# The last gate of a two-block transformer kernel goes in two parts around its projection, and several seam and attention steps move by a unit

### What is the reference?

```python
# block 1
x = x + mixed @ w_out[l]                          # mixed: three kinds of heads; six head
                                                  # outputs go through diff_subln first
x = x + memory_cross_attention(rms_norm(x, g_cross[l]), rms_norm(mem, g_mem[l]),
                               w_cq[l], w_ckv[l], w_co[l])
x = x + conv_glu_ffn(rms_norm(x, g_ffn[l]), w_up[l], conv_w[l], conv_b[l], w_down[l])
...
# block 2
h = h + 0.5 * rmsnorm(swiglu(u, ff1_w_gate[i], ff1_w_up[i], ff1_w_down[i]), ff1_post_g[i])
u = rmsnorm(h, mix_pre_g[i])
...
o = jnp.concatenate([rmsnorm(o_attn, attn_out_g[i]), rmsnorm(o_rec, rec_out_g[i])], axis=-1)
h = h + rmsnorm(o @ w_out[i], mix_post_g[i])
u = rmsnorm(h, ff2_pre_g[i])
h = h + 0.5 * rmsnorm(swiglu(u, ff2_w_gate[i], ff2_w_up[i], ff2_w_down[i]), ff2_post_g[i])
gate = jax.nn.sigmoid(rmsnorm(h, ple_pre_g[i]) @ w_ple_gate[i])
h = h + rmsnorm(gate * (p[i] @ w_ple_proj[i]), ple_post_g[i])
```

### What does the change do?

The 32 units of the gate and the 4 of the projection were one after the other: gate columns 0 to 3, projection columns 0 to 3. Now the order is gate 0 and 1, projection 0 to 2, gate 2 and 3, projection 3; the norm's statistic moves into the second half of the gate. The load of `p` is issued ahead of the seam. At the four seams of block 2 the split of the last of four leading units moves from ahead of the norm's square root to behind the second chunk of the new operand. In `w_co` four chunks of the next operand are prepared inside columns 2 and 3. The squares of the differential norm go a step earlier and ahead of the other steps of the norm; the statistic of the cross norm has no wait behind it; the weights of a sparse head are worked out one step behind its maximum, not two; the first column of `wo_a` is read out at step 5, not 6.

```diff
-          ("ff2_up", 22, 8), ("ff2_down", 4, 22), ("ple_gate", 4, 8), ("ple_proj", 4, 1)]
+          ("ff2_up", 22, 8), ("ff2_down", 4, 22), ("ple_gate", 2, 8), ("ple_p", 3, 1), ("ple_gb", 2, 8), ("ple_pl", 1, 1)]
-TURNS_OF_ROPE = {3: (0, 8, 6), 10: (1, 0, 7), 12: (2, 2, 6), 23: (3, 12, 7), 36: (4, 16, 6), 52: (5, 4, 7), 54: (6, 6, 7)}
-NSTART = [50, 54, 58, 62, 66, 70, 73, 77]
+TURNS_OF_ROPE = {3: (0, 8, 6), 10: (1, 0, 7), 12: (2, 2, 6), 23: (3, 12, 7), 36: (4, 16, 6), 53: (5, 4, 7), 55: (6, 6, 7)}
+NSTART = [50, 54, 58, 62, 66, 70, 74, 78]
...
-                            stat("cross", colsum, bank=(bank_of(ph["c0"]) + 4) % 8 + 3)
+                            stat("cross", colsum, bank=(bank_of(ph["c0"]) + 4) % 8 + 3, wait=False)
...
                     act.activation(dst(c), src(c), ACT.Copy, scale=v(gain, c)).then_inc(xs_hi, 1)
+                    if c == 1 and norm in FIRST_X:
+                        split(ph["u0"] + 3, 0)
...
                         take_halves(ph, post)
                         post_squares(post)
-                        splits(ph, c, i, ph["upc"] - 1)
                         return
...
-            gemm("w_co")
-            prep(lambda c: X[:, c, :], "g_ffn", lambda c: OPR[:, c, 0, :], "ffn", PH["up"], "ffn")
+            ph = PH["w_co"]
+            for c in range(4):
+                splits(ph, c, 0)
+                if c >= 2:
+                    act.wait_ge(ssq_src, SRC["ffn"] + 1)
+                    for k in (2 * c - 4, 2 * c - 3):
+                        act.activation(OPR[:, k, 0, :], X[:, k, :], ACT.Copy, scale=v("g_ffn", k)).then_inc(xs_hi, 1)
+                take(ph, c, 0)
+            square("ffn", 0)
+            prep(lambda c: X[:, c, :], "g_ffn", lambda c: OPR[:, c, 0, :], "ffn", PH["up"], "ffn", start=4)
...
             post_squares("mix_post")
-            split(ph["u0"] + 15 + LEAD, 0)
             std("mix_post")
...
+            take_two(ga)
+            for c in range(3):
+                splits(gp, c, 0)
+                take(gp, c, 0)
+            splits(gb, 0, 0, 0, 1)
+            std("ple_pre", bank=stat_bank(gb))
...
+            take(gb, 1, 0)
+            take_halves(PH["ple_pl"], "ple_post")
+            sigmoid(3)
+            post_squares("ple_post")
...
             def sub_norm(step):
                 for j in range(3):
+                    if step == 26 + 3 * j:
+                        o = HF[:, (12 + 2 * j) * T:(14 + 2 * j) * T]
+                        dve.wait_ge(d_o, 6)
+                        dve.tensor_tensor(HF[:, DSQ + 512 * j:DSQ + 512 * (j + 1)], o, o, ALU.mult).then_inc(d_sq, 1)
+                for j in range(3):
                     o = HF[:, (12 + 2 * j) * T:(14 + 2 * j) * T]
                     sq = HF[:, DSQ + 512 * j:DSQ + 512 * (j + 1)]
-                    if step == 27 + 3 * j:
-                        dve.wait_ge(d_o, 6)
-                        dve.tensor_tensor(sq, o, o, ALU.mult).then_inc(d_sq, 1)
...
-                if s - 2 in NSTART:
-                    n_weights(NSTART.index(s - 2))
+                if s == 51:
+                    dve.wait_ge(gt_tp, 1)
+                    dve.tensor_copy(HF[:, NGT:NGT + 48], acc[:, 7, 0:48]).then_inc(gt_ready, 1)
+                if s - 1 in NSTART:
+                    n_weights(NSTART.index(s - 1))
...
-                if n in (6, 7, 11, 15):
-                    c = (6, 7, 11, 15).index(n)
+                if n in (5, 7, 11, 15):
+                    c = (5, 7, 11, 15).index(n)
...
+            splits(gb, 1, 0, 2)
+            collect(gb, 1, 0, gate(3))
+            collected(gb, 1, 0)
+            apply_rstd(3)
+            early_fold("ple_post")
+            for h in range(2):
+                t = T2[:, 2 * h:2 * h + 2, :]
+                collect_half(PH["ple_pl"], "ple_post", h, t, acc_free if h else half_c)
```

More of the change, by code:

```diff
@@ L303, in stat_bank @@
         def stat_bank(ph):
-            return bank_of(ph["c0"] + (ph["name"] in PAIRED)) + 3
+            return bank_of(ph["c0"] + (1 if ph["name"] in PAIRED + ["ple_gb"] else 0)) + 3
         def shared_tile(g, t):
@@ L326, in last_quarter, with last_of @@
                     "ple_post": (HFc[:, 32:36, :], y_done, 4)}[name]
+        def last_of(ph):
+            return ph["c0"] + ph["cbs"] - 1
         def post_bank(name):
-            return 7 if name == "mix_post" else (bank_of(PH[UNDER[name]]["c0"] + 3) + 4) % 8 + 3
+            return 7 if name == "mix_post" else (bank_of(last_of(PH[UNDER[name]])) + 4) % 8 + 3
         def v(name, c=0, n=1):
@@ L345, in program @@
         POSTS = {n: i for i, n in enumerate(["final", "ff1_post", "mix_post", "ff2_post", "ple_post"])}
-        UNDER = {"final": "down", "ff1_post": "ff1_down", "mix_post": "wo_r", "ff2_post": "ff2_down", "ple_post": "ple_proj"}
+        UNDER = {"final": "down", "ff1_post": "ff1_down", "mix_post": "wo_r", "ff2_post": "ff2_down", "ple_post": "ple_pl"}
         HALF_T1 = {n: i + 1 for i, n in enumerate(["final", "ff1_post", "ff2_post", "ple_post"])}
@@ L401, in program @@
         NGT = NC + 30 + 256
-        assert NGT + 48 <= FC * 512
+        NSW = NGT + 850
+        assert NSW + 33 <= FC * 512
         POS = nc.alloc_sbuf_tensor_at("POS", [32, T], I32, offset=at["h"] + 4 * NP)
@@ L515, in _ @@
             stream("ple_gate", *plain(a["w_ple_gate_2"]))
-            stream("ple_proj", *plain(a["w_ple_proj_2"]))
+            stream("ple_p", *plain(a["w_ple_proj_2"]))
+            stream("ple_gb", *plain(a["w_ple_gate_2"], 2 * NB))
+            stream("ple_pl", *plain(a["w_ple_proj_2"], 3 * NB))
             for g in range(4):
@@ L545, in post_stat @@
                 pe.wait_ge(colsum_ready, N[name] + 1)
-                pe.wait_ge(acc_free, PH[UNDER[name]]["c0"] + 3)
+                pe.wait_ge(acc_free, last_of(PH[UNDER[name]]))
                 pe.matmul(acc[:, post_bank(name), 0:T], ones[:, :], colsum, start=True, stop=False)
@@ L561, in late_stat @@
             def late_stat(norm, ph):
-                pe.wait_ge(acc_free, ph["c0"] + (2 if ph["name"] in PAIRED else 1))
+                pe.wait_ge(acc_free, ph["c0"] + (2 if ph["name"] in PAIRED else 0 if ph["name"] == "ple_gb" else 1))
                 pe.wait_ge(colsum_ready, N[norm] + 1)
@@ L574, in gemm @@
                 chunks = 1024 // width
-                late = 2 if name in PAIRED else 1
+                late = 0 if name == "ple_gb" else 2 if name in PAIRED else 1
                 def block(c, i):
@@ L792, in _ @@
                 m_values(h)
-            gemm("w_co", *from_op(XS["catt"]))
+            gemm("w_co", lambda k: OPR[:, 4 + k, :, :], lambda u: pe.wait_ge(xs_lo, XS["catt"] + 2 * (u + 1)))
             def from_hidden(f):
@@ L811, in _ @@
             vsw = HF[:, NV:NV + 1024].rearrange("p (b g t d) -> p b g t d", b=2, g=2, t=2)
-            swap = HF[0:32, OF * T:OF * T + 32]
+            swap = HF[0:32, NSW:NSW + 32]
             def gate_unit(n, g, u):
@@ L1020, in _ @@
                      u == 0, u == 3)
-                if n == 1:
+                if n == 2:
                     pe.wait_ge(var_ready, N["attn"] + 1)
@@ L1028, in _ @@
             post_stat("ff2_post")
-            gemm("ple_gate", *from_op(XS["ple"]), norm="ple_pre")
-            gemm("ple_proj", lambda k: HR[:, 8 + k, :, :], lambda u: pe.wait_ge(xs_lo, XS["p"] + 1))
+            from_p = (lambda k: HR[:, 8 + k, :, :]), (lambda u: pe.wait_ge(xs_lo, XS["p"] + 1))
+            gemm("ple_gate", *from_op(XS["ple"]))
+            gemm("ple_p", *from_p)
+            gemm("ple_gb", *from_op(XS["ple"]), norm="ple_pre")
+            gemm("ple_pl", *from_p)
             post_stat("ple_post")
@@ L1069, in take, with take_two @@
                 act.activation(T1[:, 0:tiles, :], acc[:, b:b + tiles, T:2 * T], ACT.Copy).then_inc(t1_full, 1)
-            def take_pair(ph, norm):
+            def take_two(ph):
                 u0 = ph["u0"]
@@ L1079, in take_pair @@
                 split(u0 + 19, 0)
-                split(u0 + 20, 0)
+            def take_pair(ph, norm):
+                take_two(ph)
+                split(ph["u0"] + 20, 0)
                 std(norm, bank=stat_bank(ph))
             def take_halves(ph, name):
-                g = ph["c0"] + 3
+                g = last_of(ph)
                 b = bank_of(g)
-                act.wait_ge(units_used, ph["u0"] + 4 * ph["upc"])
+                act.wait_ge(units_used, ph["u0"] + ph["cbs"] * ph["upc"])
                 act.wait_ge(acc_free, g)
@@ L1135, in std, with prep @@
                                bias=SM[:, 60:61] if factor == 1.0 else SM[:, 61:62]).then_inc(var_ready, 1)
-            def prep(src, gain, dst, norm=None, ph=None, sq=None):
+            def prep(src, gain, dst, norm=None, ph=None, sq=None, start=0):
                 paired = ph and ph["name"] in PAIRED
-                for c in range(DC):
+                for c in range(start, DC):
                     if ph and not paired and c >= 6 and c % 2 == 0:
@@ L1513, in _ @@
             gemm("ff2_down", post="ff2_post")
```

(110 more changed lines are left out.)

7 lines of the change are left out of this document (2 added, 5 removed).

### What did one profiled run look like?

The page is one execution under the profiler, slowest core; times in us unless marked ns, Lnnn a source line. Parts: engine busy times, 40 slices in busy tenths (PEclk is TensorE's granted clock), DMA queues, the critical chain, the costliest instruction groups (busy, mean ns, idle before and its releaser), DMA issues.

```text
span 3367.0 us, 51352 instructions
## 1 busy us (share of the span) xinstructions
PE 3265.1 (97%) x19952; PEld 2898.2 (86%) x19952; DVE 2096.7 (62%) x2273; ACT 1583.2 (47%) x1887; POOL 87.6 (3%) x38
## 2 busy tenths in 40 slices
PE   8999998999999999999999999998999999999996
PEld 7989987888888888888888888988988888888885
DVE  6666666766665546665555548656886655555476
ACT  5444455544454435444444335445544444444353
POOL 0000200000000100000000000000010000000001
PEclk9999999999999999999999999999999999999998
DMA  7544554666666555665665554743446666555542
GB/s 256 175 147 151 181 169 144 187 188 189 188 181 195 188 189 161 190 189 182 193 187 189 189 190 140 219 131 107 156 151 194 181 197 188 185 190 189 189 166 97
DMA packets 321867, 595.78 MB, mean 177 GB/s; under 512 B 18276, under 2 KB 41988, under 8 KB 321732
## 3 DMA queue, kind: packets, MB, share of 16 engines
q1 hardware_dynamic: 313856, 587.27, 55.8%
q10 hardware_dynamic: 7876, 6.63, 0.7%
HBM read 591.70 MB, written 2.13 MB: 176 GB/s over the span
## 4 chain that ended last, share of the span: by engine, by line
PE 91%; DVE 5%; ACT 2%; issue 1%; POOL 0%; DMA 0%; ACTq 0%; POOLq 0%; DVEq 0%
PE acc L603 26%; PE acc L605 24%; PE acc L608 23%; PE acc L641 4%; PE acc L644 4%; PE acc L643 4%; ACT wh L1051 1%; DVE wl L1543 1%; DVE T L1747 0%; DVE RSTD L1688 0%; DVE SM L2135 0%; ACT HF L1385 0%; ACT S L1385 0%; DVE X L1752 0%; PE acc L658 0%
## 5 line engine op out<-in xcount | busy, mean ns | idle before, releaser
L1543 DVE TENSOR_TENSOR wl<-raw,wh 128x1024 fp32r<-128x1024 f32 x1112 | 1381.6, 1251 | 1089.2 <-ACT wh L1051 1088.1
L1051 ACT ACTIVATE wh<-raw 128x1024 fp32r<-128x1024 f32 x1112 | 1165.8, 1057 | 1342.0 <-PE acc L608 1054.8
L605 PEld LDWEIGHTS acc<-OPR,wl 128*128 128x128 f32 x4992 | 941.4, 189 | 207.3
L603 PE MATMUL acc<-OPR,wh 128*128 128x512 f32 x2658 | 1042.7, 398 | 19.6 <-DVE OPR L1717 11.9
L605 PE MATMUL acc<-OPR,wl 128*128 128x256 f32 x4992 | 1011.8, 279 | 0.0
L608 PE MATMUL acc<-OPR,wh 128*128 128x512 f32 x2334 | 924.7, 396 | 0.0
L603 PEld LDWEIGHTS acc<-OPR,wh 128*128 128x128 f32 x2658 | 506.4, 191 | 40.4 <-issue 19.0
L605 PEld LDWEIGHTS acc<-HR,wl 128*128 128x128 f32 x2208 | 414.8, 188 | 94.9
L603 PE MATMUL acc<-HR,wh 128*128 128x512 f32 x1138 | 447.0, 396 | 3.5 <-DVE T L1557 2.3
L605 PE MATMUL acc<-HR,wl 128*128 128x256 f32 x2208 | 439.6, 278 | 0.0
L608 PEld LDWEIGHTS acc<-OPR,wh 128*128 128x128 f32 x2334 | 438.3, 188 | 0.0
(11 more groups left out here) (344 smaller groups left out, 2009.9 us busy)
## 6 DMA issues: line engine op xcount, KB each, us to landing
raw<-in_w_up SPq DMA_DIRECT2D x176, 512.0 KB, 4.3
raw<-in_ff_w_gate SPq DMA_DIRECT2D x176, 512.0 KB, 3.8
raw<-in_ff_w_up SPq DMA_DIRECT2D x176, 512.0 KB, 4.4
raw<-in_ff_w_down SPq DMA_DIRECT2D x176, 512.0 KB, 3.7
raw<-in_w_in SPq DMA_DIRECT2D x170, 512.0 KB, 3.9
raw<-in_w_down SPq DMA_DIRECT2D x88, 512.0 KB, 3.8
raw<-in_w_out SPq DMA_DIRECT2D x64, 512.0 KB, 3.7
raw<-in_w_ple_gate SPq DMA_DIRECT2D x32, 512.0 KB, 4.0
```

What stands on the lines that cost most here:

```text
L603: pe.matmul(acc[:, b + t, :], wh[:, s, col:col + P], x, start=first, stop=False)
L605: mm = pe.matmul(acc[:, b + t, 0:T], wl[:, s, col:col + P], x[:, 0, :], start=False, stop=last and t % 2 == 0)
L1051: act.activation(wh[:, s, :], raw[:, s, :], ACT.Copy).then_inc(hi_done, 1)
L1543: dve.tensor_tensor(wl[:, s, :], raw[:, s, :], wh[:, s, :].bitcast(F32), ALU.subtract)\
```

### What were the times without the change?

| what | value |
|---|---|
| time, median of 3 runs | 3368.23 us (3367.66 to 3368.59) |
| profiled execution | 3369.36 us, span 3367.0 us |
| TensorE matmul busy | 3265.1 us, 97% |
| VectorE busy | 2096.7 us, 62% |
| ScalarE busy | 1583.2 us, 47% |
| TensorE share of the chain that ended last | 91% |
| granted TensorE clock, mean | 0.989 |

### What happened to the run time?

New time over old: 0.9884, so faster.

The changed kernel takes 3329.43 us (median of 4 runs, 3328.18 to 3333.37) against 3368.41 us before (4 runs, 3367.66 to 3368.78): a ratio of 0.9884, with a 95% interval of 0.9871 to 0.9896. That is 39 us.

The account below looks back on a forecast made before the run. The prediction took TensorE, busy for 97% of the span, as the bound. Its terms, 10 + 8 + 4 + 3 + 1.5 + 1 + 2 = 29.5 us, took 3368.2 to 3338.7; it predicted 3339 us, between 3329 and 3350.

Parts of the forecast that it names:

- TensorE bounds, and only its waits can be won: Whole kernel: TensorE is busy for 97% of the span, so the change can win only what it idles.
- The heads, 8 us: Sparse attention's heads: TensorE waits 9.8 us for scaled weights; starting them some 2 us sooner gives 8 us back.
- The differential norm, 4 us: Differential norm: its squares cost 5.6 us of waits; 4 counted, since long reciprocals stay ahead of some splits.
- The end, 10 us: Last gate and projection: the 9.4 us wait for GpSimd's late sums goes; 10 us counted, some short projection waits stay.
- The mixer's output projection, 3 us: Its first output column is read out 4.0 us late; 3 counted, as the recurrence's long steps delay a split or two.
- The seams, 2 us: The split leaves the path ahead of the square root: 0.7 us at three seams, nothing at the mixer's; 2 counted.
- w_co, 1.5 us: Around w_co TensorE idles 5.8 us; the last column must still be read out before paired columns, so 1.5 counted.
- The statistic of the cross norm: The cross statistic was counted to give 1 us.
- The way to the other side: Splits moved among chunks and head steps starve TensorE more than waits removed, its clock falling: about 3378 us; slower, chance 0.02.

Follow-up runs that it names:

- the head steps alone: The kernel before with only the change's sparse-head steps (weights, copy of the gates, two rope turns, last two heads, recurrence's scaling): 3356.97 us, ratio 0.9965.

### Why the prediction came out as it did

The forecast was 3339 us, 29.5 us faster, and the kernel took 3329.43 us, 39 us faster: the direction was right, and the measured time lies inside the range of 3329 to 3350 by less than half a microsecond. The size was a quarter too low, and several terms missed in ways that cancelled.

The main cause of the measured outcome is that TensorE, which sets the time with 97% busy, waits less for VectorE's and GpSimd's small steps: its idle time fell from 101.9 to 73.4 us. The rest is its own pace: with fewer stops it spent less time at the lower of its two clocks, and its busy time fell by 12.6 us. Three places carry 31.9 of the 41.1 us between the two traces: the sparse heads, the last gate and the differential norm. With the scaled weights of the sparse heads one step earlier and nothing else but the copy of the gates that they need, the kernel took 3352.45 us against 3368.69, ratio 0.9952 (0.9935 to 0.9968). With the last gate in two parts alone it took 3360.55 against 3369.69, ratio 0.9974. With the differential norm's squares a step earlier alone it took 3361.01 against 3369.69, ratio 0.9977.

- **TensorE bounds, and only its waits can be won: half right.** This is the step that failed. The sum of the waits came out well, 29.5 us forecast and 28.5 us of idle time gone, but in part by luck, as the heads (9.0 for 8) and the differential norm (5.6 for 4) gave more than their terms, and the end (8.4 for 10) and the mixer's projection (2.1 for 3) less. And TensorE's busy time fell too, from 3265.1 to 3252.5 us for the same 19952 matmuls, and the forecast had no term for it. In the trace before, the granted clock fell from 2.4 to 1.2 GHz behind 11 of the 16 waits of 2 us or more that followed TensorE's first matmul, and matmuls of 128x256 behind one of them took 0.41 us and not 0.28. It did not fall behind the other five (2.0 to 2.4 us), and it fell behind one of 1.9 us. The prediction named this clock only as a danger, and not as something that a removed wait gives back. The test of it took no wait away: with matmuls whose result is thrown away inside the waits of the heads, the differential norm and the output projection, in the old order, the kernel took 3365.30 us against 3369.69, ratio 0.9985 (0.9975 to 0.9994), and its own matmuls had 5.9 us less busy time. The Trainium skill, in "TensorE: Matmul & The Clock Gate", Terms, puts the penalty at the throttled time times one minus the clock ratio. By the granted clock over whole spans the lower clock's time went from (1 - 0.989) x 3367.0 x 2 = 74 us to (1 - 0.993) x 3325.9 x 2 = 47 us, so by that rule an estimate of 14 us less, give or take some 3 us, as the clock is read to three digits. The traces have 12.6 us less busy time; the rule's figure also counts idle time at the lower clock.
- **The heads, 8 us: mis-sized, measured 14.4.** The idle time lost was 9.0 us and the busy time 5.3. With only the weights of each head a step earlier, and the copy of the gates that they need, this stretch lost 17.1 us, 11.7 of idle time and 5.4 of busy time. The two rope turns, the two last heads and the recurrence's scaling, which moved with it in the change, took back 2.8 us: TensorE waited 4.9 us for ScalarE where it waited 3.7 us without them, and 1.4 us for a rope turn where it waited for none. The forecast took the 2 us by which the weights start sooner as the most that each of four waits could give, yet waits up to 3.3 us went in full; and it left out two more waits for the weights, 2.2 us in all, which went too.
- **The differential norm, 4 us: mis-sized, measured 7.8.** I kept back part of its 5.6 us of waits for the norm's reciprocals of 3.35 us ahead of splits. The reciprocals did stay ahead of splits, but TensorE waited for no split behind them, and all 5.6 us went, with 2.2 us of busy time.
- **The end, 10 us: the step right, measured 9.7, of which 8.4 idle and 1.3 busy time that had no term.** GpSimd's last add now ends 9 us ahead of the fold that needs it, and the wait of 9.4 us became 1.9. The short waits between projection columns stay, at 1.0 us of 2.3.
- **The mixer's output projection, 3 us: the sum right by luck, its cause only in part.** It lost 3.0 us. The column read out earlier did remove the 4.0 us, but TensorE then waited for the next splits, up to 2.2 us, as forecast; the recurrence's norm a step later, which had no term, gave 1.8 us by itself, which leaves about 1.2 us for the column.
- **The seams, 2 us: the sum right by luck, two terms off.** The split moved from ahead of the norm's square root to behind the second chunk gave -1.0, +1.5, -1.9 and -0.7. At the mixer's seam I wrote that nothing changes. VectorE feeds TensorE there without slack, so the split of 1.23 us among its chunks is paid there: the waits rose from 6.5 to 8.4 us, and did so too with nothing but the seams and the recurrence's norm changed. The second feed-forward's seam gave more than 0.7, but 0.4 of idle and 1.5 of busy time.
- **w_co, 1.5 us: the wait right, the sum too high, measured 0.6.** The wait fell from 5.8 to 4.4 us, as forecast, but 0.7 us more of busy time stood behind it; the last column's read-out stays, and stands behind the split and the two prepared chunks. The statistic of the cross norm, without the wait behind it, was forecast at 1 us and gave 1.4.
- **The way to the other side** did not come: splits and head steps starved TensorE nowhere by more than they freed, except at the mixer's seam.

What stays open: how much of the 1.6 us of busy time that went in the memory attention belongs to the change. The wait there is 2.7 us in both traces; the clock fell behind it before (0.83 granted over the 10 us from 508 us) and not after (1.00 from 499 us), and none of the kernels with one part of the change lost more than 0.3 us there. Stretches at the lower clock also come and go between executions where no instruction differs: the trace with the differential norm's squares alone is 3.0 us shorter between 262 and 461 us, with no wait less. So the 12.6 us of busy time hold for two executions, and not to the microsecond; the 5.3 us of the heads came back in both runs of their steps (5.3 and 5.4).

### What carries over to other kernels?

Where TensorE bounds, list its waits by what ended them, and look at what the engine that was late did just before: often it is a small step behind a large one for which it was idle a moment earlier, and one place in its program is all that must change. Price such a wait with the pace of the matmuls behind it as well as with its length. When steps are moved together, run the one that carries the gain alone: here its companions cost 2.8 us by the traces.

### What did the runs show of the hardware?

- A wait of 2.21 us was followed by matmuls at the lower clock, and the 15 us around it had a granted clock of 0.89. With seven fp32 matmuls of 128x128 on idle data, 1.73 us of work, in the same wait, the granted clock over these 15 us was 1.00. A wait alone does not settle it: behind waits of 2.33 us (at 42 us) and 2.16 us (at 3227 us) the kernel before kept a clock of 1.00.
- The clock also falls where the program has not changed. With the head steps alone, the untouched stretch from 230 to 262 us had a granted clock of 0.89, against 0.95 before. The 23 runs of the kernel before on that chip spread from 3366.79 to 3373.48 us, which is more than the gain from the fillers, 4.4 us between medians. The two lines, with the head steps alone and then before:

```profile
230.00:262.00 32.00, 26.64 (x185) 25.12 (x184) 20.19 (x18) 10.31 (x12) 0.00 (x0) 0.89 0.40 129
```

```profile
230.00:262.00 32.00, 26.63 (x199) 24.72 (x198) 22.22 (x19) 11.85 (x13) 0.00 (x0) 0.95 0.40 120
```

- VectorE's splits take longer beside GpSimd's adds. After, in the gate's second half:

```profile
3286.55 1.22 DVE L1583 TENSOR_TENSOR wl<-raw,wh 128x1024 fp32r<-128x1024 f32 x1
3288.30 2.30 DVE L1583 TENSOR_TENSOR wl<-raw,wh 128x1024 fp32r<-128x1024 f32 x1 [0.54 <-ACT wh L1061]
3291.09 2.85 DVE L1583 TENSOR_TENSOR wl<-raw,wh 128x1024 fp32r<-128x1024 f32 x1 [0.49 <-ACT wh L1061]
```

The first began ahead of GpSimd's add at 3286.78 us and took its usual 1.22 us; the next two began inside an add and ended about 1.1 us behind its end (3286.78 + 2.74 = 3289.52, 3289.60 + 3.26 = 3292.86). The Trainium skill, in "SBUF — State Buffer", "SBUF: two separate sides", says that the two engines share a pair of ports under an exclusive lock, which the one that starts first holds for its whole instruction, when the VectorE instruction has two SBUF inputs and the GpSimd one reads SBUF. The trace agrees, with splits of 2.30 and 2.85 us against 1.22. With four units of lead TensorE did not wait for these splits, so the sums moved off the end at no cost that the waits show.
